# The next step's exponentials ahead of the copy of turned probabilities, and taps and first mask in another order between samples and prompt

### What does this kernel compute?

```python
def mla_attend(q_lat, q_rope, ckv, krope, mask):
    s = (einsum('bthr,bsr->bhts', q_lat, ckv) + einsum('bthe,bse->bhts', q_rope, krope)) * ATTN_SCALE
    if mask is not None:
        s = where(mask[None, None], s, NEG_INF)
    p = softmax(s, axis=-1)
    return einsum('bhts,bsr->bthr', p, ckv)

def mixer_layer(h, p, pos, ...):
    z = rmsnorm(h, ln_in) @ w_in
    c_q, c_kv, k_r, g_a, u_val, u_gate, g_c = split(z)
    ...                                   # queries, latents; samples also attend to 256 cached rows
    y_a = rmsnorm(o_a * silu(g_a), ln_out_a)
    u = u_val * sigmoid(u_gate)
    v = causal_dwconv(concatenate([past, u]), conv_w, conv_b)     # 31 taps, 512 channels
    v = silu(layernorm(v, ln_conv_g, ln_conv_b))
    y_c = rmsnorm(v * silu(g_c), ln_out_c)
    h = h + concatenate([y_a, y_c]) @ w_out
    gate = sigmoid(rmsnorm(h, ln_pg) @ w_pg)
    return h + gate * (p @ w_pe)
```

### What was edited?

On ScalarE the exponential of step n + 1 is issued before the copy of the turned probabilities of step n, in sample steps and prompt units; the first prompt unit's exponential is issued right after the last sample step. On VectorE, in the last sample step, all its four taps and one tap of the group "turn" come before the rotated queries are written, where two taps came before and two after. The first prompt mask then has no taps of "turn" ahead of it (two before), three behind it, then the filler's low halves and gates, then three more; before, six followed the mask and the low halves came last. The group "turn" has 7 taps instead of 8, and the unit groups take the taps that follow it in the list one earlier.

```diff
--- before.py
+++ after.py
@@ -88,7 +88,7 @@
 TAP = {place: _take(n) for place, n in zip(("z7", "z8", "z9", "l10", "l11", "q0", "q1", "g13"), (8, 3, 3, 6, 6, 2, 2, 4))}
 for _n in range(NB):
     TAP[_n] = _take(3 + _n % 2)
-TAP["turn"] = _take(8)
+TAP["turn"] = _take(7)
 for _u in range(UNITS):
     TAP[NB + _u] = _take(2 + _u % 2)
 EMBED = UNITS - 5
@@ -1164,8 +1164,8 @@
 
             cache_out(0)
             cache_out(1)
+            probs(0, PAST + P)
             for s in range(NB):
-                probs(s, PAST + P)
                 if s:
                     sample_out(s - 1)
                 if s < NB - 2:
@@ -1177,6 +1177,9 @@
                 filler_out(s)
                 if s in (0, 1):
                     turned_u_out(2, (s,))
+                if s < NB - 1:
+
+                    probs(s + 1, PAST + P)
                 probs_out(s, 3)
 
             def embedding_out(half, t):
@@ -1190,6 +1193,7 @@
                 act.wait_ge(ln_done, TILES * l + t + 1)
                 av(TH[:, k % 2, :], VT[:, 512 * t:512 * (t + 1)], ACT.Tanh, scale=0.5).then_inc(v_tanh, 1)
 
+            probs(NB, P)
             sample_out(NB - 1)
             value_rows_out(2)
             turned_u_out(3, (0,))
@@ -1198,7 +1202,6 @@
             filler_out("prep")
             for u in range(UNITS):
                 h, i = divmod(u, 4)
-                probs(NB + u, P * (i + 1))
                 if u == 0:
                     filled_wait(act, (l, "oa"))
                     drain_inc(copy(OTOK[:, TILES - 1, :], bank((l, "oa"))[:, :]), (l, "oa"))
@@ -1215,6 +1218,8 @@
 
                         act.wait_ge(conv_done, CONVS * (l + 1))
                     embedding_out(0, u - EMBED)
+                if u < UNITS - 1:
+                    probs(NB + u + 1, P * ((i + 1) % 4 + 1))
                 probs_out(NB + u, i + 1)
                 if u >= UNITS - V_EARLY:
                     v_tanh_out(u - (UNITS - V_EARLY))
@@ -1462,9 +1467,9 @@
                     sample_mask(s + 1)
                     taps(s)
                 else:
-                    taps(TAP[s][:2])
+                    taps(s)
+                    taps(TAP["turn"][:1])
                     queries_out(0)
-                    taps(TAP[s][2:])
                 filler_gate(s)
 
             def head_out(h):
@@ -1503,10 +1508,10 @@
                 elif TILES + 1 < n < 2 * TILES:
                     normed(n - TILES)
 
-            taps(TAP["turn"][:2])
             mask(NB, P, MASK[:, 512 - P:512])
-            taps(TAP["turn"][2:])
+            taps(TAP["turn"][1:4])
             filler_gate("prep")
+            taps(TAP["turn"][4:])
             for u in range(UNITS):
                 h, i = divmod(u, 4)
                 if u < UNITS - 1:
```

### What does the profiler show before the change?

The page is one execution under the profiler, slowest core; times in us unless marked ns, Lnnn a source line. Parts: engine busy times, 40 slices in busy tenths (PEclk is TensorE's granted clock), DMA queues, the critical chain, the costliest instruction groups (busy, mean ns, idle before and its releaser), DMA issues.

```text
span 839.6 us, 10488 instructions
## 1 busy us (share of the span) xinstructions
PE 782.7 (93%) x3782; PEld 604.3 (72%) x3782; DVE 572.2 (68%) x1093; ACT 410.7 (49%) x944; POOL 67.9 (8%) x104
## 2 busy tenths in 40 slices
PE   5999999989998899999999999998999889999992
PEld 4789778656765578888888878775667556888881
DVE  3337968789894786546553687888898567656455
ACT  3654644644355563353374464555444547223544
POOL 5000123000000430000000012210000011000000
PEclk9999999999999999999999999999999999999996
DMA  9622222110000163322272232111000003342203
GB/s 304 182 73 75 70 66 81 33 51 25 26 1 1 34 204 114 127 76 76 78 236 66 76 91 71 54 60 51 26 26 0 1 1 117 125 135 76 76 1 125
DMA packets 40569, 65.26 MB, mean 78 GB/s; under 512 B 7774, under 2 KB 19898, under 8 KB 40502
## 3 DMA queue, kind: packets, MB, share of 16 engines
q1 hardware_dynamic: 37354, 58.45, 21.8%
q0 software_dynamic: 3104, 6.12, 2.5%
q10 hardware_dynamic: 60, 0.02, 0.0%
HBM read 57.86 MB, written 7.17 MB: 77 GB/s over the span
## 4 chain that ended last, share of the span: by engine, by line
PE 80%; DVE 9%; ACT 7%; issue 2%; DMA 1%; SPq 0%; DVEq 0%; ACTq 0%
PE acc L598 17%; PE acc L600 17%; PE acc L599 17%; PE sharedT L532 5%; PE sharedS L775 4%; PE acc L711 4%; DVE VT L1374 3%; PE sharedT L764 3%; PE sharedO L787 3%; ACT JUNK L944 2%; PE sharedT L758 2%; DVE WLO L1310 1%; PE sharedS L532 1%; PE sharedO L532 1%; ACT WHI L948 1%
## 5 line engine op out<-in xcount | busy, mean ns | idle before, releaser
L598 PE MATMUL acc<-WHI,XHI 128*128 128x512 f32 (+1 forms) x720 | 309.9, 430 | 4.3 <-DVE WLO L1310 2.3
L600 PE MATMUL acc<-WHI,XLO 128*128 128x512 f32 (+1 forms) x720 | 279.1, 388 | 0.0
L599 PE MATMUL acc<-WLO,XHI 128*128 128x512 f32 (+1 forms) x720 | 278.5, 387 | 0.0
L1374 DVE SCALAR_TENSOR_TENSOR VT<-UX,CWT,VT 128x640 f32<-128x640 f32 x240 | 211.8, 883 | 5.1
L1310 DVE SCALAR_TENSOR_TENSOR WLO<-WR,GT,WHI 128x512 fp32r<-128x512 f32 (+1 forms) x144 | 100.1, 737 | 102.6 <-ACT WHI L948 102.6
L598 PEld LDWEIGHTS acc<-WHI,XHI 128*128 128x128 f32 x720 | 135.9, 189 | 36.9 <-issue 8.3
L599 PEld LDWEIGHTS acc<-WLO,XHI 128*128 128x128 f32 x720 | 136.1, 189 | 29.3 <-issue 6.8
L600 PEld LDWEIGHTS acc<-WHI,XLO 128*128 128x128 f32 x720 | 135.5, 188 | 26.9
L948 ACT ACTIVATE WHI<-WR,GT 128x512 fp32r<-128x512 f32 (+1 forms) x144 | 94.9, 710 | 113.5 <-PE acc L600 108.8
L948 ACT ACTIVATE PT<-sharedT 128x384 f32<-128x384 f32 (+1 forms) x80 | 35.9, 448 | 69.5 <-PE sharedT L532 69.4
L787 PEld LDWEIGHTS sharedO<-V,PT 128*128 128x128 f32 x320 | 44.1, 191 | 19.9 <-issue 15.2
(11 more groups left out here) (189 smaller groups left out, 854.3 us busy)
## 6 DMA issues: line engine op xcount, KB each, us to landing
WR<-in_w_in_dram SPq DMA_DIRECT2D x32, 256.0 KB, 3.1
WR<-in_w_in_dram SPq DMA_DIRECT2D x16, 512.0 KB, 3.6
WR<-in_w_out_dram SPq DMA_DIRECT2D x16, 512.0 KB, 3.6
WR<-in_w_pg_dram SPq DMA_DIRECT2D x16, 512.0 KB, 3.5
WR<-in_w_in_dram SPq DMA_DIRECT2D x8, 416.0 KB, 3.4
residual_spill<-H SPq DMA_DIRECT2D x5, 512.0 KB, 3.5
H<-residual_spill SPq DMA_DIRECT2D x10, 256.0 KB, 3.2
H<-in_x_prompt_dram SPq DMA_DIRECT2D x4, 512.0 KB, 7.6
```

The source lines that it names most:

```text
L598: mm(out, hi, w_hi, start=(first and k == 0), stop=False)
L599: mm(out, hi, w_lo, start=False, stop=False)
L600: last = mm(out, lo, w_hi, start=False, stop=(final and k == 1))
L1374: ins = stt(out=out, in0=src, scalar=w, in1=out, op0=ALU.mult, op1=ALU.add)
```

### How fast was the old version?

| | before |
|---|---|
| median of 3 runs (lowest to highest) | 841.51 us (840.98 to 842.02) |
| profiled execution, its time / its span | 841.38 / 839.6 us |
| granted TensorE clock, mean | 0.988 |
| PE busy | 782.7 us (93%) |
| DVE busy | 572.2 us (68%) |
| ACT busy | 410.7 us (49%) |
| POOL busy | 67.9 us (8%) |
| chain that ended last, by engine | PE 80%, DVE 9%, ACT 7%, issue 2%, DMA 1% |

### What happened to the run time?

The edit cost 1.2% of the run time.

| | before | after |
|---|---|---|
| median of 4 runs (lowest to highest) | 841.58 us (840.98 to 842.02) | 851.83 us (850.30 to 852.72) |
| ratio after / before, 95% interval | | 1.0121 (1.0108 to 1.0135) |
| profiled execution, its time / its span | 841.38 / 839.6 us | 850.30 / 848.5 us |
| granted TensorE clock, mean | 0.988 | 0.989 |

The kernel became 10.2 us slower; 4.3 us had been forecast. The page of the changed kernel: span, busy time of each engine, granted clock in 40 slices.

The account below looks back on a forecast made before the run. TensorE, busy for 93% of the span, was taken to bound the kernel. 841.5 + 2.6 (mask) + 2.2 (copies) = 846.3 us, lowered to 845.8 us for possible hiding, range 842.0 to 849.0.

Parts of the forecast that it names:

- That TensorE sets the pace, and only its waits matter: Where the change acts: TensorE is busy for 93% of the span, so only its waits can be won or added to.
- That the second prompt mask comes 1.3 us later in each layer: Passage: low halves wait for ScalarE's high halves, three taps follow; TensorE restarts at 179.3 against 177.99, 2.6 us in all.
- The taps moved ahead of the rotated queries cost nothing: Last sample step on VectorE: the three taps moved ahead fill idle time there and cost nothing.
- That the next exponential costs 1.1 us per layer where convolution rows are turned: Two neighbouring units: exponentials of 0.73 and an estimated 0.4 us come before the copy TensorE awaits; 2.2 us in all.
- That elsewhere the early exponentials fall into ScalarE's idle time: Outside the turning of convolution rows: exponentials moved ahead of the copy mostly fall into ScalarE's idle time; no cost added.
- Another 0.5 us the forecast had taken off its own sum: Turning of convolution rows: later idle time may hide some of the 2.2 us, so 845.8 us instead of 846.3.
- The strongest counter-case: Passage: VectorE arrives early, both 1.6 us waits vanish, kernel takes 838.4 us; faster by over 0.2% was given 0.15.

### Why was the prediction wrong?

The main cause of the 10.2 us: both halves of the change made something late that TensorE was already waiting for, or had only tenths of a us to spare for. Of the 8.9 us between the two profiled executions, 3.5 us arise where TensorE waits for the copy of turned probabilities in three sample steps of each layer, 2.2 us where it waits for that copy at the turning of convolution rows, and 3.0 us where it waits for the mask in the passage from samples to prompt. Repairs confirm both halves. With the copy put back ahead of the exponential in five steps of each layer the kernel took 846.36 us instead of 851.83, so the early exponential costs 5.5 us there. With all six taps ahead of the low halves it took 842.72 us, 9.1 us less. These add up to more than 10.2 us because the second repair also removes most of the 1.6 us wait, and the half clock behind it, that the kernel before had in each layer. With both repairs it took 836.83 us, 15.0 us less than the changed kernel and 4.7 us less than the kernel before.

**That TensorE sets the pace, and only its waits matter: right.** Its busy time went from 782.7 to 785.4 us, and most of the 8.9 us lies in its waits.

**That the second prompt mask comes 1.3 us later in each layer: right, slightly low.** Having only three taps to do before the low halves, VectorE was to run dry there and then still have three taps to do. It sat idle 4.21 us, and TensorE's wait went from 1.59 to 3.06 us, 1.5 us per layer. With VectorE's half of the change alone that wait was 3.06 us too. The taps moved ahead of the rotated queries cost nothing, as said: the queries' product still set the start of that step, after 1.50 us of VectorE idle time where 2.64 us had stood.

**That the next exponential costs 1.1 us per layer where convolution rows are turned: right.** TensorE fell back by 0.7 and 0.4 us at the two units there.

**That elsewhere the early exponentials fall into ScalarE's idle time: this step failed.** It was argued from who waits for the exponential, and not from who waits for the copy that it was moved ahead of. In sample steps 5 and 6 ScalarE comes to the copy straight from the gate's tanh work, and in step 0 from copies of convolution rows. TensorE had waited only 0.30 us for the copy at the sample values, once in each layer, so the line was among the smallest; but its slack in these steps was a few tenths at most, and the exponential with its accumulator read puts the copy's start back by 0.6 us. The sum had nothing for this. It added 0.5, 0.7 and 0.6 us, 1.7 us in each layer and 3.5 us in all, of the 4.6 us that the forecast lacked of the profiled pair (8.9 us measured, 4.3 forecast). Another 0.5 us the forecast had taken off its own sum, for later idle time that would hide some of the copies' price; none was hidden. Putting the copy first in these steps, and at the turning of convolution rows, brought TensorE's wait at the sample values back from 3.8 to 0.6 us.

**The clock was left out of the sum.** The kernel before already ran part of each passage at 1.2 GHz instead of 2.4, a mean granted clock of 0.91 over 18 us, behind its wait of 1.6 us. The Trainium skill, TensorE: Matmul & The Clock Gate, Part 1, gives these two levels as the only ones of this gate; the trace agrees, a product of line 599 taking 0.63 us in that stretch (at 179.86) and 0.39 us outside it. By itself the clock was hardly a part of the difference between the two profiled executions (0.91 in both, in each passage; the stretch behind the wait took 4.04 and 4.13 us before, 4.14 and 3.91 after). It explains why the halves don't add up simply, 3.3 and 4.5 us against 10.2. With ScalarE's half alone, the exponentials early and VectorE in its old order, the wait was 0.89 us, the clock stayed full and the kernel took 844.47 us; 3.1 us of half clock that the kernel before pays were gone. With VectorE's half alone the wait was 3.06 us, one passage showed 0.81 and the kernel took 845.72 us. And it is why the repair of the taps gave 9.1 us where the waits alone make 2 * (3.06 - 0.41) = 5.3; the shorter stretches behind them make 3.0 more.

These terms explain 8.9 us between the profiled executions. The medians lie 10.2 us apart, as the other three runs of the changed kernel took 1.0 to 2.4 us more than the profiled one, and why is open. A longer half-clock stretch in one passage, which cost 1.0 us in the trace with VectorE's half alone, would fit only one of them (851.27 us at a mean clock of 0.986); the others took 852.72 and 852.38 us at 0.988 and 0.989, and the profiled one had 0.989. A later start would fit as well: in four of the five test kernels' traces TensorE reached the sample steps 0.8 to 1.4 us later than in the kernel before, and in the changed kernel's trace only 0.12. Neither was seen in a trace of the changed kernel.

**The strongest counter-case** was that VectorE would reach the passage ahead of time, with one tap less, and the waits of 1.6 us would vanish. It failed on one detail: what VectorE waited for in the passage was ScalarE's high halves, so arriving early only made it idle. With the six taps kept together ahead of the low halves the waits did nearly vanish, at 0.41 us in each layer.

### What carries over to other kernels?

When an operation is moved ahead of another on an in-order engine, ask who waits for the one that is overtaken, and how much slack it has in each step, above all in the steps where the engine has other work just before; a wait of 0.3 us in the profile means that there is no slack at all. The Trainium skill, PSUM — Partial Sum Buffer, Engine vs sequencer instructions, states that ScalarE's and VectorE's queues are strictly first in, first out; the traces agree, the copy of step 5 starting at 156.19, right behind the exponential's accumulator read, where in the kernel before it began right behind the tanh work at 154.92. Keep independent work together ahead of an instruction that waits for another engine, and nothing behind it that a third engine needs soon: three taps on the wrong side of the low halves cost 2.7 us of wait in each layer.

### What did the runs show of the hardware?

A wait of TensorE cost more than its length. In the traces where it waited 1.6 to 3.1 us in the passage, products behind the wait ran at half clock, and the stretch from the third unit's scores to the next values took 3.9 to 4.8 us; where it waited 0.41 or 0.9 us, 2.53 to 2.55 us. Of the 9.1 us that keeping the six taps together gave, 2 * (3.06 - 0.41) = 5.3 us are the wait and (4.14 - 2.53) + (3.91 - 2.54) = 3.0 us this stretch. The time is not a smooth function of the wait: waits of 3.06 us in the first passage stood beside a granted clock of 0.91 over 18 us in the changed kernel and 0.81 with the VectorE half alone and with the five copies put first. What decides between these is not settled by the runs.

The clock also varies with the program unchanged. Among the 22 executions of the kernel before that were timed beside the experiments, eleven had a mean granted clock of 0.988 and took 841.1 to 842.5 us; three had 0.992 and took 838.1, 838.7 and 839.4 us. The gap of about 3 us is twice the 1.5 us that the half clock costs in one passage of the trace. That both passages kept the full clock in those three is an inference, as none of them was traced; if so, a wait of 1.6 us does not always bring the half clock.

The start of the kernel varies too. The turning of the first sample's probabilities started at 125.24 us in the kernel before, 125.36 in the changed kernel and 125.34 with ScalarE's half alone, but at 126.03 to 126.65 in the other four kernels, whose code differs from these only from the sample steps on. In those four, TensorE's products ran slow for longer: four turnings that began between 14.5 and 15.1 us took 1.06 us, where the same four took 0.60 us at 13.04 in the kernel before and at 14.38 in the changed kernel. So a single pair of profiled executions can hide or add over 1 us.
